# Hybrid decoder step on 8 cores: rotary in four operations placed inside the mixer's closing, paired exponentials, gelu of v moved, and two FFN blocks moved into the last mixed tile

**Profiler page.** The page is one execution under the profiler, slowest core; times in us unless marked ns, Lnnn a source line. Parts: engine busy times, 40 slices in busy tenths (PEclk is TensorE's granted clock), DMA queues, the critical chain, the costliest instruction groups (busy, mean ns, idle before and its releaser), DMA issues.

```text
span 878.2 us, 15336 instructions; the slowest of 8 cores (875.0 to 878.4 us)
## 1 busy us (share of the span) xinstructions
PE 779.0 (89%) x5107; PEld 436.0 (50%) x5161; DVE 427.4 (49%) x900; ACT 340.1 (39%) x592; POOL 255.5 (29%) x348
## 2 busy tenths in 40 slices
PE   0367979988799978699999999999999999999995
PEld 0223445544444444356545654565466546654872
DVE  3312476767766756433355425542554255316416
ACT  2135568887686878523302320232023202210210
POOL 1422267766666755542010001000100010001001
PEclk9997999999999999899999999999999999999999
DMA  9999939981239992499814001400140014001201
GB/s 153 153 176 191 138 89 176 184 175 53 87 86 186 197 200 79 103 173 231 125 49 168 1 1 49 169 1 1 49 168 1 1 49 144 1 1 71 75 1 48
DMA packets 49110, 87.83 MB, mean 100 GB/s; under 512 B 9973, under 2 KB 30165, under 8 KB 49002
## 3 DMA queue, kind: packets, MB, share of 16 engines
q0 software_dynamic: 34128, 37.49, 30.6%
q1 hardware_dynamic: 14906, 49.37, 17.0%
HBM read 105.99 MB, written 20.32 MB: 144 GB/s over the span
## 4 chain that ended last, share of the span: by engine, by line
PE 69%; issue 8%; ACT 6%; DVE 6%; POOL 5%; DMA 5%; DVEq 0%; SPq 0%; POOLq 0%; ACTq 0%
PE ps L914 19%; PE ps L918 18%; PE ps L941 17%; PE ps L728 5%; PE ps L880 3%; DMA W<-w_in 3%; PE ps L701 2%; DMA expsink<-sinks 1%; ACT RX L1172 1%; DMA RX<-xp 1%; ACT L1090 1%; POOL RX L581 1%; POOL RH L593 1%; PE ps L773 1%; POOL rstd L543 1%
## 5 line engine op out<-in xcount | busy, mean ns | idle before, releaser
L1241 ACT ACTIVATE sg<-ps 128x384 f32<-128x384 f32 (+1 forms) x132 | 62.1, 472 | 329.3 <-PE ps L914 329.2
L1450 DVE TENSOR_TENSOR RH<-sg,ps 128x384 bf16<-128x384 f32 (+1 forms) x132 | 70.1, 531 | 176.3 <-PE ps L918 136.9
L941 PE MATMUL ps<-W,RH 128*128 128x512 bf16 x688 | 151.1, 379 | 0.8
L728 PE MATMUL ps<-W,RH 128*128 128x512 bf16 (+1 forms) x525 | 116.5, 370 | 10.1 <-ACT RH L1064 5.5
L941 PEld LDWEIGHTS ps<-W,RH 128*128 128x128 bf16 x704 | 69.0, 98 | 82.2
L541 POOL TENSOR_SCALAR rsP<-mvP 128x1 f32<-128x1 f32 x17 | 14.7, 863 | 291.7 <-DVE mvP L1258 285.3
L914 PE MATMUL ps<-RH,WA 128*128 128x384 bf16 (+1 forms) x528 | 93.2, 320 | 0.2 <-DVE RH L1450 0.2
L918 PE MATMUL ps<-RH,WA 128*128 128x384 bf16 (+1 forms) x528 | 93.1, 320 | 0.0
L914 PE MATMUL ps<-RH,RX 128*128 128x384 bf16 (+1 forms) x528 | 91.9, 317 | 0.0
L918 PE MATMUL ps<-RH,RX 128*128 128x384 bf16 (+1 forms) x528 | 91.9, 317 | 0.0
L728 PEld LDWEIGHTS ps<-W,RH 128*128 128x128 bf16 x552 | 53.8, 102 | 65.1 <-issue 25.4
(11 more groups left out here) (171 smaller groups left out, 985.3 us busy)
## 6 DMA issues: line engine op xcount, KB each, us to landing
RX<-w_ada POOLq DMA_DIRECT2D x12, 1024.0 KB, 21.4
RR<-x1d SPq DMA_DIRECT2D x24, 512.0 KB, 4.4
x1d<-RX SPq DMA_DIRECT2D x17, 512.0 KB, 7.3
yp<-RR SPq DMA_DIRECT2D x15, 512.0 KB, 2.7
RX<-xp SPq DMA_DIRECT2D x12, 512.0 KB, 6.4
xa<-x1d SPq DMA_DIRECT2D x10, 512.0 KB, 6.0
W<-w_down POOLq DMA_DIRECT2D x1, 3584.0 KB, 31.1
WA<-w_gate POOLq DMA_DIRECT2D x1, 2816.0 KB, 27.2
```

The costliest lines, as they stand in the source:

```text
L728: ins = e.matmul(out=out[:, 0:w], lhsT=hT[:, k, :], rhs=w_in_sb[:, k, c0:c0 + w], start=(k == 0), stop=(k == 7))
L941: ins = e.matmul(out=bank(b + half), lhsT=hidT[:, f, t * 128:(t + 1) * 128], rhs=wd_sb[:, f, half * 512:(half + 1) * 512], start=(f == 0), ...
L1241: e.activation(out=sg[:, (f % 2) * 384:(f % 2) * 384 + N], in_=bank(2 * (f % 2))[:, 0:N], func=AF.Silu).then_inc(s_si, 1)
L1450: e.tensor_tensor(out=hidT[:, f, 0:N], in0=sg[:, (f % 2) * 384:(f % 2) * 384 + N], in1=bank(2 * (f % 2) + 1)[:, 0:N], op=ALU.mult).then_in ...
```

**Old kernel.**

| what | value |
|---|---|
| time before, 3 runs | median 880.79 us (879.18 to 927.63) |
| profiled execution, its own time | 880.77 us |
| its span, slowest core (core 7) | 878.4 us |
| spans of the 8 cores | 875.0 to 878.4 us |
| TensorE busy, of 878.2 us | 779.0 us (89%) |
| VectorE, ScalarE, GpSimd busy | 427.4, 340.1, 255.5 us |
| 200 to 240 us: TensorE, VectorE, ScalarE, GpSimd busy of 40 us | 33.07, 25.90, 26.58, 23.98 us |
| 440 to 480 us (FFN), the same | 40.00, 23.47, 3.68, 5.25 us |
| start of the closing's gain on GpSimd (L581), successive tiles | 116.09, 131.52, 146.80, 162.37, 177.97, 193.25, 211.20, 230.54, 247.99, 263.26, 280.95, 298.48, 316.33, 336.32 us |
| one FFN gate or up block of 8 matmuls (L914 or L918) in steady state | 1.46 us each, one starts every 1.30 us |

**Computes.**

```python
def _rotary(x, pos):                       # 8 q heads and 2 k heads, first 16 of 64 columns
    ...
    x1 = xf[..., :half]                    # half = 8
    x2 = xf[..., half:ROT_DIM]
    out = jnp.concatenate([x1 * cos - x2 * sin, x2 * cos + x1 * sin, xf[..., ROT_DIM:]], axis=-1)

def _project(h, w_in, pos, sgu_g, sgu_b):
    z = h @ w_in                           # 1024 -> q 512 | k 128 | v 128 | zu 512 | zv 512
    ...
    u = jax.nn.gelu(zu)
    gv = _layer_norm(jax.nn.gelu(zv), sgu_g, sgu_b)
    return q, k, v, u, gv

# mixer of a 128-row tile
mix = jnp.concatenate([attention(q, k, v, sinks), u * (tril(w_s) @ gv + b_s)], axis=-1) @ w_o
x   = LN1(ALPHA * x + gate1 * mix)
# ffn
x   = LN2(ALPHA * x + gate2 * ((silu(h @ w_gate) * (h @ w_up)) @ w_down))   # h = modulated LN0(x)
```

**Patch.** Four edits:

- The rotary of a tile takes 4 operations in place of 6: both halves of the 16 rotated columns are multiplied by the cosine in one operation of 160 elements a row, and by the sine in another; the two combining operations stay.
- From position 3 on, the rotary of position p is issued within the closing of position p - 2, behind the second half's residual and ahead of that half's statistics, in place of behind the closing.
- The exponentials of two neighbouring PSUM banks are one instruction of 1,024 elements a row in place of two of 512; on ScalarE the gelu of v goes ahead of the closing's norm.
- In iteration 18 TensorE takes `gate_up(0, 0)` ahead of the transposes of the last mixed tile and `gate_up(0, 1)` ahead of its output projection; VectorE takes `gated(0, 1)` ahead of the last closing.

```diff
--- before.py
+++ after.py
@@ -1010,6 +1010,12 @@
                     transpose_values()
                 if early:
                     project_u(p)
+                if p == NPOS:
+
+                    e.wait_ge(s_h2a, h2a_count(2))
+                    e.wait_ge(s_h2d, 3)
+                    e.wait_ge(s_gu, NQ)
+                    gate_up(0, 0)
                 if late:
                     transpose_mix(p - 1)
                 if p + 1 < NPOS:
@@ -1017,17 +1023,14 @@
                 if early:
                     scores(p)
                 if p == NPOS:
-
-                    e.wait_ge(s_h2a, h2a_count(2))
-                    e.wait_ge(s_h2d, 3)
-                    gate_up(0, 0)
+                    gate_up(0, 1)
                 if late:
                     project_out(p - 1)
 
             for g, qs in enumerate(GROUPS):
                 nxt = GROUPS[g + 1] if g + 1 < NG else []
                 for f in range(NF):
-                    if g or f:
+                    if g or f > 1:
                         gate_up(g, f)
                     if (g, f) in TURN:
                         transpose_h2(TURN[g, f])
@@ -1162,8 +1165,7 @@
                     e.wait_ge(s_pv, m - 1)
                 for kvh in range(2):
                     e.wait_ge(s_sc, 2 * m - 1 + kvh)
-                    for b in (2 * kvh, 2 * kvh + 1):
-                        ins = e.activation(out=PT[:, b * 512:(b + 1) * 512], in_=bank(1 + b), func=AF.Exp, scale=0.125)
+                    ins = e.activation(out=PT[:, kvh * 1024:(kvh + 1) * 1024], in_=bank(1 + 2 * kvh, 2), func=AF.Exp, scale=0.125)
                     ins.then_inc(s_ex, 1)
 
             def norm_close(p):
@@ -1203,10 +1205,11 @@
                     copy_values_t()
                 if early:
                     table(AF.Gelu_apprx_tanh, 0)
+                if early:
+                    gelu_v(p)
                 if mixed(p - 2):
                     norm_close(p - 2)
                 if early:
-                    gelu_v(p)
                     copy_qk_t(p)
                 if p in KEYS_IN:
                     copy_cache_t(KEYS_IN[p])
@@ -1348,24 +1351,23 @@
             def rotate(p, src, dst, h0, more=()):
 
                 nh = 10 - h0
-                x1_, x2_ = src[:, h0:10, 0:8], src[:, h0:10, 8:16]
-                cs = cos_sb[:, pos_col(p), :].unsqueeze(1).broadcast_to([128, nh, 8])
-                sn = sin_sb[:, pos_col(p), :].unsqueeze(1).broadcast_to([128, nh, 8])
-                rv = [rt[:, k, 0:nh * 8].rearrange("p (h d) -> p h d", d=8) for k in range(4)]
+                x_ = src[:, h0:10, 0:16].rearrange("p h (a d) -> p h a d", a=2)
+                cs = cos_sb[:, pos_col(p), :].unsqueeze(1).unsqueeze(1).broadcast_to([128, nh, 2, 8])
+                sn = sin_sb[:, pos_col(p), :].unsqueeze(1).unsqueeze(1).broadcast_to([128, nh, 2, 8])
+                xc, xsn = [rt[:, 2 * n:2 * n + 2, :].rearrange("p a b -> p (a b)")[:, 0:nh * 16].rearrange("p (h a d) -> p h a d", a=2, d=8)
+                           for n in range(2)]
                 e.wait_ge(s_vf, p + 1)
                 e.wait_ge(s_trig, 2)
                 if p:
                     e.wait_ge(s_rot, p)
-                e.tensor_tensor(out=rv[0], in0=x1_, in1=cs, op=ALU.mult)
-                e.tensor_tensor(out=rv[1], in0=x2_, in1=sn, op=ALU.mult)
-                e.tensor_tensor(out=rv[2], in0=x2_, in1=cs, op=ALU.mult)
-                own.done(e.tensor_tensor(out=rv[3], in0=x1_, in1=sn, op=ALU.mult))
+                e.tensor_tensor(out=xc, in0=x_, in1=cs, op=ALU.mult)
+                own.done(e.tensor_tensor(out=xsn, in0=x_, in1=sn, op=ALU.mult))
                 own.settle()
                 for d in more:
-                    e.tensor_tensor(out=d[:, :, 0:8], in0=rv[0][:, 8:10, :], in1=rv[1][:, 8:10, :], op=ALU.subtract)
-                    e.tensor_tensor(out=d[:, :, 8:16], in0=rv[2][:, 8:10, :], in1=rv[3][:, 8:10, :], op=ALU.add)
-                e.tensor_tensor(out=dst[:, h0:10, 0:8], in0=rv[0], in1=rv[1], op=ALU.subtract)
-                e.tensor_tensor(out=dst[:, h0:10, 8:16], in0=rv[2], in1=rv[3], op=ALU.add).then_inc(s_rot, 1)
+                    e.tensor_tensor(out=d[:, :, 0:8], in0=xc[:, 8:10, 0, :], in1=xsn[:, 8:10, 1, :], op=ALU.subtract)
+                    e.tensor_tensor(out=d[:, :, 8:16], in0=xc[:, 8:10, 1, :], in1=xsn[:, 8:10, 0, :], op=ALU.add)
+                e.tensor_tensor(out=dst[:, h0:10, 0:8], in0=xc[:, :, 0, :], in1=xsn[:, :, 1, :], op=ALU.subtract)
+                e.tensor_tensor(out=dst[:, h0:10, 8:16], in0=xc[:, :, 1, :], in1=xsn[:, :, 0, :], op=ALU.add).then_inc(s_rot, 1)
 
             def heads(t):
                 return t.rearrange("p (h d) -> p h d", d=64)
@@ -1414,7 +1416,8 @@
                 e.tensor_tensor(out=pc, in0=pc, in1=m01c_sb[:].unsqueeze(1).unsqueeze(1).broadcast_to([128, 2, 64, 8]),
                                 op=ALU.mult).then_inc(s_ptc, 1)
 
-            def close_mixer(p):
+            def close_mixer(p, early):
+
 
                 xt = x1s[p % 2]
                 for half in range(2):
@@ -1430,6 +1433,8 @@
                     ins = e.scalar_tensor_tensor(out=xt[:, c], in0=xb(p)[:, c], scalar=ALPHA, in1=f_, op0=ALU.mult, op1=ALU.add)
                     if half:
                         ins.then_inc(s_txr, 1)
+                        if early:
+                            rotate_qk(p + 2)
                         e.wait_ge(s_txr, p)
                     else:
                         own.done(ins)
@@ -1565,8 +1570,8 @@
                     ada(4)
                     ada(5)
                 if mixed(p - 2):
-                    close_mixer(p - 2)
-                if early:
+                    close_mixer(p - 2, early)
+                elif early:
                     rotate_qk(p)
                 if late:
                     attended(p - 1)
@@ -1593,13 +1598,14 @@
                 if p == SMP:
                     mask_cached()
             gated(0, 0)
-            close_mixer(NPOS - 1)
+            gated(0, 1)
+            close_mixer(NPOS - 1, False)
 
             for g, qs in enumerate(GROUPS):
                 if g:
                     close(qs[0] - 1)
                 for f in range(NF):
-                    if g or f:
+                    if g or f > 1:
                         gated(g, f)
                     if g and f == 0:
                         close_stats2(qs[0] - 1)
```

**Outcome.** Change in run time: +2.9%.

The changed kernel takes 907.08 us in the median of 4 runs (905.63 to 908.94), against 881.9 us before. The ratio to the kernel before is 1.0294, with a 95% interval of 1.0275 to 1.0313: about 26 us slower. The medians in this document are over all runs of a kernel, some of which fell into a slower state of the chip (927.63 us is one of the four before), while the ratios compare runs outside it.

What follows compares the result with a forecast made beforehand. The prediction took a loop over several engines, none of them full, to set the mixer stage's pace. It added 32 us for later closing norms to 880.8 us and took off 3 us for the filled wait: 910 us, between 895 and 922.

Steps and rivals of the forecast that it cites:

- The pace of the mixer stage is set by a loop over ScalarE and GpSimd: Mixer stage: no engine is full; ScalarE's norms and GpSimd's unbroken work wait for each other and set the pace.
- The place of the rotary is the main cause: Mixer closing: second half's statistics stand behind the v copy wait and rotary; closing's terms end near 179.0 us, not 176.07.
- The norm 2.4 us later in about 8 plain tiles, 19 us: Plain mixer tiles: the closing's norm, and GpSimd behind it, start 2.4 us later in each of 8 or so.
- 1.5 to 2 us in each of 7 tiles with extra work, some 12 us: Mixer tiles with extra work: each of the 7 was taken to lose 1.5 to 2 us.
- The gelu of v fits into the new wait: ScalarE ahead of the closing's norm: the moved gelu, 0.57 us, fits into the wait for the late terms.
- Fewer and larger instructions bring almost nothing here: Mixer tile: two multiplications fewer save about 0.15 us of rotary; paired exponentials save ScalarE 0.3 us before a wait, so nothing.
- A block pair in TensorE's wait gives back 2.9 us: End of mixer stage: a block pair of 2 x 1.46 us fills TensorE's 4.38 us idle time, giving back 2.9 us.

**Why the prediction was right, and where its terms were off.**

The prediction was 910 us, in a range of 895 to 922; 907.08 us was measured. The main cause is that the rotary, which waits for ScalarE's copy of v, was put ahead of the closing's second statistics: that place alone made the kernel before 4.1% slower, and with it alone undone the changed kernel was within 0.2% of the kernel before. The sum owes part of its closeness to luck, since two terms were too large by about the same amount, one of them a cost and one a gain.

**The pace of the mixer stage is set by a loop over ScalarE and GpSimd: right.** In each iteration ScalarE's closing norm releases GpSimd's gain, GpSimd runs gain, gate terms, bias and gate values without a pause up to the next input's terms, and ScalarE's input norm, which waits for these, holds the q/k/v copies and so the next closing norm. A delay of the closing norm is a delay of the tile. The Trainium skill ("PSUM — Partial Sum Buffer", Engine vs sequencer instructions) says that the queues of ScalarE, VectorE and GpSimd are strict FIFO; the trace agrees, with statistics that sat 3.79 us behind a rotary that waited for ScalarE's v copy.

**The place of the rotary is the main cause: right, and shown from both sides.** It was put ahead of the second half's statistics of the closing. VectorE was not late with the rotary before, it had idled 0.89 us for the v copy; so the move brought nothing forward, and put the statistics behind that copy. With the rotary alone put back behind the closing, the changed kernel took 884.29 us, 1.0016 of the kernel before. With that place alone given to the kernel before, it took 918.31 us, 1.0411. With the rotary between the statistics and their aggregation, so that 0.2 us instead of 0.9 us of VectorE work stood behind it, it took 898.32 us. The plain tile's interval on GpSimd goes with it: 15.3 to 15.6 us before, 17.0 to 17.3 us with only the aggregation behind, 17.8 to 18.4 us in the changed kernel.

**The norm 2.4 us later in about 8 plain tiles, 19 us: the right delay, too many tiles.** There were 6 plain intervals, each longer by 2.4 to 3.1 us, 15.8 us together.

**1.5 to 2 us in each of 7 tiles with extra work, some 12 us: right in sum, unevenly spread.** There were 8 such intervals, and they grew by 11.2 us together. Three with extra TensorE work grew by only 0.1 to 0.3 us each, since TensorE had already made them long before (17.45, 17.69 and 17.53 us, of which it was busy 97 to 99%, near the 17.8 us of the new loop); three that prepare FFN input grew by 2.4 to 3.4 us. So the loop cost 27.0 us in these 14 intervals where the prediction had 32, and the FFN blocks gave back about 1 us where it had 3. The two differences, 5 and 2 us, leave the 3 us between 910 and 907.

**The gelu of v fits into the new wait: right.** The closing norm comes 2.41 us after ScalarE is free for it; the gelu takes 0.58 us of that, and 1.92 us of waiting are left. In the kernel before, where the rotary is not in the closing, the moved gelu costs: 885.04 us, ratio 1.0039 (1.0023 to 1.0054). The prediction did not see that it also helps: with the rotary's place alone changed and the gelu still behind the norm, the adaLN gate matmuls waited 1.9 us each time for it to free their bank, and two intervals took 21.40 and 19.69 us in place of 17.81 and 17.78 us.

**Fewer and larger instructions bring almost nothing here: right.** Four multiplications took 0.68 us from first start to last end, the two wide ones 0.56 us; a pair of wide exponentials takes 1.95 us where four took 2.07 us. That is 0.06 us for each instruction saved, and 0.12 us a tile in both cases, where the prediction had 0.15 us for the rotary and 0.3 us for the exponentials. The Trainium skill ("Perfetto Trace Analysis", Optimizing Scalar/DVE Operations) says that larger operations can improve throughput if the engine is saturated, and gives an overhead on PSUM of about 125 ns for VectorE and 51 ns for ScalarE. ScalarE's agrees with the trace; VectorE's is twice what this trace shows, and the measurement decides. VectorE is busy 47% of the span, and the saved time went into its wait.

**A block pair in TensorE's wait gives back 2.9 us: wrong.** TensorE had waited 4.38 us for the last tile's gated values, and one gate and up block pair of the FFN was moved into that wait. This is the term that failed: about 1 us came of it. The FFN blocks alone gave a ratio of 0.9995 (0.9982 to 1.0008), 881.42 us, and counted from the last tile's transposes to the end each core took about 1 us less than before. The step from "the wait is filled" to "the end comes earlier by as much" does not hold, because TensorE was not the only engine that the start of the FFN hangs on. In the changed kernel 4.38 us of wait became 1.78 us plus 2.80 us ahead of FFN block 4. The last closing's norm on ScalarE did come 2.6 us earlier behind the transposes (12.16 us in place of 14.76), but TensorE had been moved ahead by a block pair besides, and the silus of blocks 2 and 3 (ScalarE's activations, which free TensorE's banks) stood behind that norm. Block 4 started 2.6 us earlier behind the transposes, and 1.7 us of that was lost again, because its matmuls took longer right after the pause.

With that norm moved three silus later the wait ahead of block 4 went, and TensorE waited 3.35 us at the transposes of the next group's input, whose terms GpSimd computes only after the last mixer output's store has landed and three weight loads are issued; that kernel took 881.40 us, ratio 0.9993 (0.9982 to 1.0005). Its first such transposes are 2.0 us earlier than in the kernel before and its second only 0.5 us (418.74 against 419.24 us): the 1.5 us between are the slow transposes and the slow block behind the pause. For neither kernel can a gain under 0.2% be excluded by the total time.

**What to carry to other kernels.**

An instruction that waits for another engine should not be put ahead of one that a critical loop needs, however short it is: ask which engine is late at that point, and look at the idle time in front of the instruction, which said 0.89 us here. Before counting a filled wait as a gain, follow the next instruction of each engine that the later work needs: if the filled engine comes to its next wait earlier than what it waits for, the wait comes back further on. And an edit that costs alone (the gelu ahead of the norm) can be free or useful beside another one, so undo parts singly and together.

**What the runs showed of the hardware.**

A pause of TensorE can cost more than its length, because its granted clock was often low behind one. In the kernel before, with the pause of 4.38 us ahead of 370.35 us, this is the granted clock (stretch, its length, busy us, PEclk, DMA share, GB/s):

```profile
370.00:376.00 6.00, 5.66 (x25) 0.53 1.06 171
376.00:386.00 10.00, 10.00 (x58) 1.00 1.07 197
```

About half of full speed is the 1.2 GHz level, full speed the 2.4 GHz level. With the last closing's norm moved, the low clock came with the new pause instead:

```profile
370.00:376.00 6.00, 5.59 (x36) 1.00 1.05 161
...
406.00:410.00 4.00, 3.63 (x19) 0.57 1.07 223
```

A block of 8 matmuls takes 1.46 us at the high level, and the first behind a pause took 2.76 us in the one and 2.53 us in the other. Moving the pause moved the slow blocks with it, which is one more reason why the moved blocks gave so little.

It does not happen every time. The pause of 2.8 us ahead of FFN block 4 stands in the profiles of all 8 cores of the four kernels that have the blocks moved and the norm in its old place. On 25 of these 32 cores the way from the last transposes to the next group's was 37.0 to 37.1 us, on the other 7 it was 35.45 us, without the slow blocks. One of the 7 (the FFN blocks alone, core 2) had the full clock behind its pause of 2.80 us, where the slowest core had 0.72 over 6 us:

```profile
384.30:390.00 5.70, 5.70 (x36) 1.00 1.05 144
```
